# A two-layer hybrid decoder on eight cores: where down-projection pieces, weight casts and residual additions are put

### Which function is being tuned?

```python
for l in range(DEPTH):                                  # 2
    mod = silu(c) @ mod_w[l] + mod_b[l]
    sh1, sc1, g1, sh2, sc2, g2 = split(mod, 6)
    h = rms_norm(x, mix_pre_g[l]) * (1.0 + sc1) + sh1
    z_a, z_b, z_c = split(h @ w_in[l], [768, 1536])
    y_a = spatial_gating(gelu(z_a), ...)                # u * (tril(w_s) @ layer_norm(v) + b_s), chunks of 128
    y_b = conformer_conv(z_b, ...)                      # silu(layer_norm(depthwise conv of 31 taps of a * sigmoid(g)))
    y_c = multiscale_pool(z_c, ...)                     # trailing means over 2, 4, 8, 16, minus the token, a small matmul
    y = concatenate([rms_norm(y_a), rms_norm(y_b), rms_norm(y_c)]) @ w_out[l]
    x = x + g1 * rms_norm(y, mix_post_g[l])
    h = rms_norm(x, ffn_pre_g[l]) * (1.0 + sc2) + sh2
    u = causal_depthwise_conv(h @ ffn_up[l], ffn_conv_w[l], ffn_conv_b[l])   # 2 x 2816 columns, 3 taps
    ug, uv = split(u, 2)
    y = (gelu(ug) * uv) @ ffn_down[l]                   # 2816 -> 1024
    x = x + g2 * rms_norm(y, ffn_post_g[l])
```

### What was edited?

The early down pieces of the first two output blocks, four of eight matmuls each, become nine of two to four matmuls in j = 11 to 19, and the `post_m` products move from j = 12 to 15 to j = 12, 14, 16, 18; the squares after them move too. The statistic of the next tile comes after one more pair of down pieces. Layer 0's 19 cast jobs are given out as 1, 1, 2, 2, 4, 5, 4 over tiles 1 to 7, where before they were 3 in each of tiles 1 to 6 and 1 in tile 7. At the two layers' ends `add_f` runs on VectorE, right after each `post_f`; the loads of the next layer's tile 1 wait for one quarter each; in the last tile VectorE also adds the squares. In the first mixer tile of layer 1 the squares of tile 1, its statistic and its normalisation stand later in their engines' order. The counter of the additions has another name (`x_out` for `g_fx`). Lines around the hunks are cut.

```diff
@@ -35,18 +35,19 @@
 POSTJ = 11
 YFJ = 4
-YMJ = 12
-FPJ = 15
+YMJ = [12, 14, 16, 18]
+FPJ = [14, 16, 18, 20]
 XJ = 7
 SFJ = [11, 13, 15, 17]
...
 CASTJ = [6, 12, 19]
 KP = ((0, 8), (8, 16), (16, 22))
-EARLYJ = {11: (1, 0), 13: (0, 0), 18: (0, 1), 19: (1, 1)}
+EARLYJ = {11: (1, 0, 0, 8), 12: (0, 0, 0, 3), 13: (0, 0, 3, 6), 14: (0, 0, 6, 8), 15: (0, 1, 8, 11), 16: (0, 1, 11, 14),
+          17: (0, 1, 14, 16), 18: (1, 1, 8, 12), 19: (1, 1, 12, 16)}
 WSEQ = []
 for _j in range(NJ):
     WSEQ.append(("up", _j))
-    if _j in (11, 18):
+    if _j in (11, 15):
         WSEQ.append(("dn", 0, EARLYJ[_j][1]))
 WSEQ += [("dn", 0, 2)] + [("dn", pr, p) for pr in range(1, 4) for p in range(3)]
@@ -59,7 +60,7 @@
 
 def sums(kind, i):
-    return 4 if kind in ("post", "fpre") and i % NT == 0 else SUMS[kind]
+    return 4 if kind in ("post", "fpre") and i % NT == 0 or (kind, i) == ("fpost", L * NT - 1) else SUMS[kind]
 
 
@@ -155,6 +156,7 @@
 JOBS = [("up", b) for b in range(11)] + [("dn", b) for b in range(8)]
 JPT = -(-len(JOBS) // NT)
+FIRST = [0, 0, 1, 2, 4, 6, 10, 15, len(JOBS)]
 
 
@@ -376,7 +378,7 @@
     g_pow = sem("g_pow")
     x_add = sem("x_add")
-    g_fx = sem("g_fx")
+    x_out = sem("x_out")
 
     def ready(key):
@@ -502,7 +504,7 @@
                             mm = pe.matmul(out[:, 0:384], lhsT=HT[:, kc, tb * 128:(tb + 1) * 128], rhs=w[:, kc, :], start=kc == 0, stop=kc == 7)
                         mm.then_inc(p_ring, 1)
-                    if tb == (3 if i == 0 else 1) and t < NT - 1:
+                    if tb == (3 if t == 0 else 1) and t < NT - 1:
                         stat("pre", i + 1)
                     if tb == 2 and t > 0:
@@ -640,13 +642,13 @@
                         out_proj(l, i + 1, OUTJ.index(j))
                     if j in EARLYJ:
-                        m, p = EARLYJ[j]
-                        if p == 0:
+                        m, p, k0, k1 = EARLYJ[j]
+                        if k0 == 0:
                             if more:
                                 pe.wait_ge(*freed(("out", i + 1, 7 - m)))
                             if t > 0:
                                 pe.wait_ge(a_yf, 8 * (i - 1) + 7 + m)
-                        piece(i, m, p)
+                        piece(i, m, p, k0, k1)
                     if more and j == POSTJ:
                         stat("post", i + 1)
@@ -659,12 +661,12 @@
                 for m in (2, 3):
                     piece(i, m, 0)
+                for m in (2, 3):
+                    piece(i, m, 1)
                 if more:
                     stat("fpre", i + 1)
                 elif l + 1 < L:
                     stat("pre", i + 1)
-                for m in (2, 3):
-                    piece(i, m, 1)
                 for m in (0, 1):
                     piece(i, m, 2, 20, 22)
@@ -761,9 +763,6 @@
                 if l > 0 and t == 0:
                     rstd("fpost", i - 1)
-                    if more:
-                        for q in range(4):
-                            pre_square(i + 1, q)
                 act.wait_ge(g_halo, i + 1)
                 for c in range(2):
@@ -793,13 +792,16 @@
                         act.wait_ge(a_var, 2 * i + 1)
                         act.activation(out=VST[:, 4, :], in_=VST[:, 4, :], func=AF.Exp, scale=-0.5).then_inc(a_var, 1)
-                        if more and i > 0:
+                        if more and t > 0:
                             rstd("pre", i + 1)
                         if t > 0:
                             rstd("C", i - 1)
                             rstd("A", i - 1)
-                if i == 0:
-                    rstd("pre", 1)
+                if t == 0:
+                    if l > 0:
+                        for q in range(4):
+                            pre_square(i + 1, q)
+                    rstd("pre", i + 1)
                 act.wait_ge(v_vs, 2 * i + 2)
                 for c in range(3):
@@ -907,11 +909,11 @@
                     if more and j == POSTJ:
                         rstd("post", i + 1)
-                    if FPJ <= j < FPJ + 4:
+                    if j in FPJ:
                         if more:
-                            fpre_square(i + 1, j - FPJ)
+                            fpre_square(i + 1, FPJ.index(j))
                         elif l + 1 < L:
-                            pre_square(i + 1, j - FPJ)
+                            pre_square(i + 1, FPJ.index(j))
                 if more:
                     rstd("fpre", i + 1)
@@ -1086,6 +1088,11 @@
                                 in1=SS[:, n % 3, :].unsqueeze(1).broadcast_to([128, 2, T]), op=ALU.mult).then_inc(v_yf, 1)
 
+            def add_f(i, m):
+                b = x_load(2, i // NT, i % NT)[0]
+                v.wait_ge(v_yf, 4 * i + m + 1)
+                v.tensor_tensor(out=YF[:, 2 * m:2 * m + 2, :], in0=X[:, b, 2 * m:2 * m + 2, :], in1=YF[:, 2 * m:2 * m + 2, :], op=ALU.add).then_inc(x_out, 1)
+
             def post_m(i, m):
                 n = ST[("post", i)]
@@ -1098,6 +1105,7 @@
                     for m in range(4):
                         post_f(i - 1, m)
+                        add_f(i - 1, m)
                 v.wait_ge(*freed(("v", i, 3)))
                 v.tensor_reduce(out=VST[:, 0, :], in_=VVh, axis=AX.X, op=ALU.add).then_inc(v_vs, 1)
@@ -1117,14 +1125,15 @@
                 v.wait_ge(v_self, n)
                 v.tensor_tensor(out=VNh, in0=VVh, in1=VST[:, 5, :].unsqueeze(2).broadcast_to([128, 24, 64]), op=ALU.add).then_inc(v_vn, 1)
-                if t < NT - 1 and i > 0:
+                if 0 < t < NT - 1:
                     pre_norm(i + 1, 0)
                 gated(l, i, 2)
...
                     pool_weights(l)
                     sgu_bias()
-                    pre_norm(1, 0)
+                if t == 0:
+                    pre_norm(i + 1, 0)
                 if t > 0:
                     branch_scale(l, i - 1, "C")
@@ -1305,8 +1314,8 @@
                     if t > 0 and YFJ <= j < YFJ + 4:
                         post_f(i - 1, j - YFJ)
-                    if more and YMJ <= j < YMJ + 4:
-                        post_m(i + 1, j - YMJ)
+                    if more and j in YMJ:
+                        post_m(i + 1, YMJ.index(j))
                     if l + 1 < L and j < NJ:
                         for q in range(MQ):
@@ -1314,6 +1323,9 @@
                                 v.tensor_tensor(out=MOD[:, l + 1, s:s + 1], in0=SF[:, 0:1], in1=PV[:, l + 1, PV_MB + s:PV_MB + s + 1],
                                                 op=ALU.add).then_inc(v_mq, 1)
+                if i == L * NT - 1:
+                    for q in range(4):
+                        add_pair("fpost", i, q)
                 if l + 1 < L and not more:
                     v.wait_ge(v_mq, 48)
@@ -1395,6 +1407,7 @@
             for m in range(4):
                 post_f(L * NT - 1, m)
+                add_f(L * NT - 1, m)
 
         @block.gpsimd
@@ -1462,13 +1475,14 @@
 
             def cast_jobs(l, t, part, parts):
-                for job in JOBS[JPT * t:JPT * t + JPT][part::parts]:
+                jobs = JOBS[JPT * t:JPT * t + JPT] if l > 0 else JOBS[FIRST[t]:FIRST[t + 1]]
+                for job in jobs[part::parts]:
                     cast_job(l, job)
 
...
                 b = x_load(2, i // NT, i % NT)[0]
                 g.wait_ge(v_yf, 4 * i + m + 1)
-                g.tensor_tensor(out=YF[:, 2 * m:2 * m + 2, :], in0=X[:, b, 2 * m:2 * m + 2, :], in1=YF[:, 2 * m:2 * m + 2, :], op=ALU.add).then_inc(g_fx, 1)
+                g.tensor_tensor(out=YF[:, 2 * m:2 * m + 2, :], in0=X[:, b, 2 * m:2 * m + 2, :], in1=YF[:, 2 * m:2 * m + 2, :], op=ALU.add).then_inc(x_out, 1)
 
             def add_m(i, m):
@@ -1483,6 +1497,14 @@
                     g.wait_ge(v_ls, i + 1)
                 g.tensor_tensor(out=LS[:, 2 * k + 1, :], in0=LS[:, 2 * k, :], in1=NH[:], op=ALU.pow).then_inc(g_pow, 1)
+
+            def pool_sums(i):
+                for c in range(2):
+                    g.wait_ge(*freed(("z", i, c)))
+                g.wait_ge(g_halo, i + 1)
+                n = step(g.tensor_tensor(out=PA[:, :, 1:527], in0=ZC[:, :, 1:527], in1=ZC[:, :, 0:526], op=ALU.add))
+                g.wait_ge(g_self, n)
+                g.tensor_tensor(out=PB[:, :, 3:527], in0=PA[:, :, 3:527], in1=PA[:, :, 1:525], op=ALU.add).then_inc(g_pool, 1)
 
             def mixer_in(l, t):
@@ -1498,9 +1520,8 @@
                     step(g.memset(ZB[:, :, 0:15], 0.0))
                     g.memset(ZC[:, :, 0:15], 0.0).then_inc(g_halo, 1)
-                if l > 0 and t == 0:
-                    for m in range(4):
-                        add_f(i - 1, m)
+                if t == 0:
+                    pool_sums(i)
                 if t < NT - 1:
                     add_pairs("pre", i + 1, 0)
@@ -1510,13 +1531,9 @@
                     stage_mod(n)
                 if l == 0 and t > 0:
-                    cast_jobs(0, t - 1, 0, 2)
-                for c in range(2):
-                    g.wait_ge(*freed(("z", i, c)))
```

(35 more changed lines are left out.)

### What does the profiler show before the change?

The page is one execution under the profiler, slowest core; times in us unless marked ns, Lnnn a source line. Parts: engine busy times, 40 slices in busy tenths (PEclk is TensorE's granted clock), DMA queues, the critical chain, the costliest instruction groups (busy, mean ns, idle before and its releaser), DMA issues.

```text
span 3212.5 us, 52724 instructions; the slowest of 8 cores (3184.5 to 3212.5 us)
## 1 busy us (share of the span) xinstructions
PE 2744.9 (85%) x14852; PEld 1319.2 (41%) x14852; DVE 2189.6 (68%) x3701; ACT 1877.0 (58%) x2845; POOL 1495.9 (47%) x1025
## 2 busy tenths in 40 slices
PE   3746874999999999999976888589999999999996
PEld 1423362444444444444433445334444444444432
DVE  2846845768677686866757886376868677687673
ACT  2534624675757667576535663367675766767652
POOL 2523521447465564755544552024546455464543
PEclk9979966999999999999998997689999999999998
DMA  9789465578696776856933214724545455454542
GB/s 184 135 142 151 104 144 173 135 185 216 173 226 187 209 182 194 215 168 188 237 95 124 74 43 107 217 82 153 182 155 176 162 176 177 159 182 147 172 156 100
DMA packets 170484, 512.80 MB, mean 160 GB/s; under 512 B 17680, under 2 KB 55440, under 8 KB 167696
## 3 DMA queue, kind: packets, MB, share of 16 engines
q1 hardware_dynamic: 149120, 437.81, 42.7%
q0 software_dynamic: 21088, 71.62, 15.8%
HBM read 524.36 MB, written 91.37 MB: 192 GB/s over the span
## 4 chain that ended last, share of the span: by engine, by line
PE 56%; DVE 12%; ACT 10%; issue 8%; DMA 6%; SPq 3%; POOL 3%; another core or an unknown queue 2%; DVEq 0%; ACTq 0%; POOLq 0%
PE P L628 28%; PE P L604 10%; PE P L580 6%; PE P L503 4%; DVE R L1299 2%; DMA R<-down_b 2%; ACT R L874 2%; DVE R L1093 2%; DMA R<-taps_b 1%; DVE X L1003 1%; PE P L488 1%; DMA X<-x_fm 1%; DVE R L1065 1%; PE P L515 1%
## 5 line engine op out<-in xcount | busy, mean ns | idle before, releaser
L628 PE MATMUL P<-R 128*128 128x512 bf16 x5632 | 1279.7, 382 | 87.8 <-DVE R L1302 57.8
L628 PEld LDWEIGHTS P<-R 128*128 128x128 bf16 x5632 | 544.8, 98 | 770.1 <-issue 144.3
L890 ACT ACTIVATE R<-P,PV 128x510 f32<-128x510 f32 x704 | 541.0, 775 | 522.3 <-PE P L628 483.3
L1553 POOL TENSOR_TENSOR R<-R 128x512 bf16<-128x512 f32 x352 | 452.9, 1287 | 693.5 <-ACT R L895 683.2
L604 PE MATMUL P<-R 128*128 128x512 bf16 x2816 | 623.7, 379 | 6.9 <-DMA R<-down_b 6.9
L1302 DVE SCALAR_TENSOR_TENSOR R<-P,PV,R 128x510 f32<-128x510 f32 x704 | 526.6, 748 | 75.4 <-DVE R L1299 2.7
L1299 DVE SCALAR_TENSOR_TENSOR R<-P,PV,R 128x511 f32<-128x511 f32 x704 | 527.7, 750 | 50.3 <-DVE R L1294 1.1
L1419 POOL TENSOR_TENSOR SQ<-SQ 128x1024 f32<-128x1024 f32 x120 | 298.2, 2485 | 513.3 <-ACT SQ L923 283.0
L604 PEld LDWEIGHTS P<-R 128*128 128x128 bf16 x2816 | 274.6, 98 | 338.7 <-issue 10.5
L1294 DVE SCALAR_TENSOR_TENSOR R<-P,PV,CORR 128x2 f32<-128x2 f32 x704 | 148.9, 211 | 285.8 <-ACT R L890 284.9
L580 PE MATMUL P<-R 128*128 128x512 bf16 x1024 | 243.4, 383 | 1.7 <-ACT R L820 1.7
(11 more groups left out here) (155 smaller groups left out, 3048.5 us busy)
## 6 DMA issues: line engine op xcount, KB each, us to landing
R<-up_b SPq DMA_DIRECT2D x352, 512.0 KB, 4.1
R<-down_b SPq DMA_DIRECT2D x128, 512.0 KB, 5.0
X<-x_fm SPq DMA_DIRECT2D x64, 512.0 KB, 14.1
X<-xs_s SPq DMA_DIRECT2D x64, 512.0 KB, 5.6
R<-down_b SPq DMA_DIRECT2D x64, 384.0 KB, 4.1
up_b<-up_c POOLq DMA_DIRECT2D x22, 1024.0 KB, 15.0
xs_s<-R SPq DMA_DIRECT2D x32, 512.0 KB, 11.0
out_fm<-R SPq DMA_DIRECT2D x32, 512.0 KB, 6.8
```

What stands on the lines that cost most here:

```text
L628: mm = pe.matmul(P[:, 2 * (j % 2) + g, :], lhsT=WU[s][:, kc, g * 128:(g + 1) * 128], rhs=HTF[:, kc, :], start=kc == 0, stop=kc == 7)
L890: act.activation(out=ACC[:, n % 3, g, 2:T], in_=P[:, 2 * (j % 2) + g, 2:T], func=AF.Identity, scale=PV[:, l, PV_FW + 88 + jj:PV_FW + 89 + ...
L1553: g.tensor_tensor(out=AT[:, j - 1, :], in0=ACC[:, k % 3, 0, :], in1=ACC[:, k % 3, 1, :], op=ALU.mult).then_inc(g_at, 1)
```

### What were the times without the change?

| what | us |
|---|---|
| three timed runs | 3523.1, 3339.9, 3216.1 (median 3339.9) |
| profiled execution, its time | 3214.0 |
| span of its slowest core; of all cores | 3212.5; 3184.5 to 3212.5 |
| TensorE matmuls busy | 2744.9 (85%) |
| VectorE, ScalarE, GpSimd busy | 2189.6 (68%), 1877.0 (58%), 1495.9 (47%) |
| up matmuls (L628), 5632 of them | 1279.7, mean 0.382 |
| down matmuls (L604), 2816 of them | 623.7, mean 0.379 |
| TensorE before L628 for VectorE's L1302, over the span | 57.8 |
| busy share of the DMA engines, stretches of 30 us from 160 to 340 | 1.05, 0.99, 0.60, 0.92, 0.97, 0.58 |

### What was predicted before the run?

TensorE was taken to set the pace in the ConvFFN tiles. From 3216 us, 30 (ConvFFN tiles), 15 (layer boundary), 15 (casts) and 3 us (end) come off, 63 us, plus a few for low clock: 3150 us, range 3110 to 3195 us.

### Did it help?

The edit cost 4.0% of the run time.

The changed kernel is slower: 1.0402 times the time before, with a 95% interval of 1.0362 to 1.0442. Its profiled execution took 3338.5 us against 3214.0 us. Some executions of either kernel, 3523.1 and 3339.9 us of the one before among them, were disturbed by a lower clock on part of the chip; the ratio leaves such ones out.

The account below looks back on a forecast made before the run.

Parts of the forecast that it names:

- Most of the 4.8 us that TensorE waits for VectorE's tap in a tile should go, 30 us from the ConvFFN tiles: ConvFFN tiles: spread products and early down matmuls remove most of the wait in layer 1's seven such tiles; about 30 us.
- the row that the forecast used: Profile row of TensorE's waits for the second VectorE tap in a ConvFFN tile, 4.8 us per tile.
- 15 us at the boundary of the layers: Between the layers: loads follow their own additions, gate and value matmuls precede tile 1's statistic; 15 us.
- the 28 us: Between the layers: TensorE stands 28 us for tile 1's sum of squares, whose loads start after all products and additions.
- 15 us from casts given out later in layer 0: Layer 0's mixer: gaps of 39.73 and 22.61 us, loads behind casts; 15 us gained after some cost to tap loads.
- 3 us at the end: End of the kernel: additions on VectorE give 3 us.
- The way to the other side, 3230 us: Casts of tiles 6 and 7 grow the convolution some 50 us, VectorE's additions cancel TensorE's gain: 3230 us; no own chance.
- Low clock spared: Whole kernel: idle that vanishes also spares time at low clock, a few microseconds more.

### Why was the prediction wrong?

The forecast was 3150 us (3110 to 3195 us), 2% faster, and the kernel came out 4% slower, at 3338.5 us against 3214.0 us.

**The main cause: the early down pieces keep their weights in the five-slot ring until one step before the load that needs the slot is used.** Up and down weights share five slots, and each load waits until the fifth load before it has been used up. Before, the second early down weights stood behind step 18's up weights in the order of loads, and the fifth load after them was a down weight needed only behind step 21. In the changed kernel they stand behind step 15's and are released in step 19, and the fifth load after them is the up weight of step 20. So the transfer has no lead. Before, step 20's up weights were issued 16.2 us ahead of their use in a tile of layer 1 and landed after 4.3 us. Now they are issued 4.02 us ahead of it: TensorE waits 4.16 us and then runs two steps in 8.75 us instead of 7.07. It waits 3.5 to 5.3 us at that step in all 16 tiles. The first early down weights, released in step 14 instead of 13, likewise hold back the second ones, needed in step 15, and the up weight queued behind them. (The first of the nine early pieces is whole, with eight matmuls; the other eight have two to four.)

With the pieces and their load order put back alone the kernel fell from 3338.5 to 3227.4 us. With the statistic's place put back as well it took 3184.8 us. From there, cutting only the second pieces again, with their early load, cost 98 us (3282.4 us), and cutting only the first 8.5 us (3193.3 us), which is hardly more than the runs spread. The changed kernel with whole pieces but the same loads and releases took 3381.2 us, so the cutting itself is not what costs.

**The second cause: the next tile's statistic comes one pair of down pieces later.** In layer 1 it stands 22.9 us ahead of the next tile's first up matmul instead of 26.3 us, and the chain of ScalarE and VectorE work behind it runs into the new tile. At step 2 TensorE then stands 3.91 us instead of 0.91 us, and its step takes 5.30 us instead of 3.61. The forecast did not name this edit. Putting the statistic back alone gave 3289.2 us, 49 us less; with the pieces back as well it is worth 43 us.

Point by point:

- **Most of the 4.8 us that TensorE waits for VectorE's tap in a tile should go, 30 us from the ConvFFN tiles.** This step failed, by sign and size: the ConvFFN tiles lost 162.7 us. The forecast counted only matmuls and VectorE work per step and took the weights to be there whenever a step began. It never asked when a slot comes free, though the diff moved the load order. The short waits at steps 15 to 18 of a tile of layer 1 did go, from 4.3 to 0.7 us; the fifth wait of the row that the forecast used stands at step 2, outside the crowded steps. Even without the two causes above little is left of the 30 us. With pieces and statistic back, and the next tile's residual products and squares still spread over even steps, the waits for the tap are 18.3 us shorter over the span, but the statistic waits some 18 us in all for GpSimd's later sum of the squares. A tile of layer 1 takes 134.9 us against 135.4 before: half a microsecond, not 4.
- **15 us at the boundary of the layers.** Right in mechanism, a little smaller: the stretch from layer 1's first mixer matmul to its first up matmul went from 449.0 to 438.9 us, 10.1 us. The first load is issued 2.6 us after the first product starts instead of 13.6 us, but a wait of 11.05 us for VectorE stands where part of the 28 us was.
- **15 us from casts given out later in layer 0.** Right in size: 558.9 to 544.6 us, 14.3 us. The last mixer tile's gate matmuls start 38.9 us earlier (359.79 against 398.72 us), and the convolution gives 24.6 us back: TensorE waits 40.3 us for taps there instead of 15.9 us. So the net figure came from two larger ones, and no run put the casts back alone.
- **3 us at the end.** Mis-sized: the stretch behind the last down matmul shrank from 31.8 to 17.8 us. The statistic and its root are 3.4 us faster (8.2 us from the last down matmul to the first product, now 4.8), products and additions 3.5 us (13.4 us, now 9.95). The other 7.2 us lie behind the last addition. In the trace before, the program ends with a closing instruction of GpSimd's:

```profile
3197.89 4.38 POOLq L429
```

  The row shows its first 4.38 us, up to the end of the last addition; the instruction lasts until 3212.24 us. That is 9.97 us behind GpSimd's last addition and 7.3 us behind the landing of the last output (3204.98 us). In the changed kernel it again ends 9.97 us behind GpSimd's last work, but that is at 3303.3 us, long before the end. The forecast had no term for it.
- **The way to the other side, 3230 us.** It was looked for in the casts and in VectorE's added work. The taps did wait longer, but inside the gain above; the loss came from an order of loads that the forecast did not look at.
- **Low clock spared.** The reverse happened: the lower clock follows the new waits. The granted clock of a stretch before the first wait and of those behind the two waits (busy us of PE, PEld, DVE, ACT, POOL, then clock, DMA share, GB/s):

```profile
2500.00:2568.00 68.00, 66.82 (x309) 29.87 (x308) 57.91 (x106) 42.97 (x62) 43.98 (x26) 1.00 0.48 160
2572.60:2576.00 3.40, 3.32 (x11) 1.31 (x12) 0.00 (x0) 0.53 (x1) 1.54 (x1) 0.66 0.95 330
...
2624.30:2627.00 2.70, 2.69 (x8) 1.03 (x9) 2.46 (x6) 1.45 (x3) 1.26 (x1) 0.61 0.03 6
```

After 68 us at a clock of 1.00 (2.4 GHz) a stand of about 4 us is followed by 0.66 and 0.61, mostly the 1.2 GHz level; that is the 1.7 us that each of the two waits costs on top. The Trainium skill (TensorE: Matmul & The Clock Gate, section "What's actually happening") says that the throttled clock is the resting state and that activity releases it; the trace agrees.

### What carries over to other kernels?

When work that holds a buffer of a ring is spread over more steps, write down for each load which release it waits for and in which step its data are needed; the steps between are its lead, and they must cover the transfer. Check this whenever the order of loads changes, even if the matmuls per step come out better balanced. And a short statistic that starts a long chain on other engines belongs as early as its inputs allow: 3.45 us of delay here cost 3.4 us of waiting and 1.7 us of low clock in each of 12 tiles. In exchange it had only spared the statistic a wait of up to 1.4 us for GpSimd's last sum, whose squares had been moved to later steps.

### What did the runs show of the hardware?

- The same hold cost more in layer 0 than in layer 1: with only the second pieces cut a tile of layer 0 grew by 8.7 us (140.0 to 148.7) and one of layer 1 by 4.4 us (134.9 to 139.3). The load for step 20 is not the difference, since it landed in 3.3 to 4.8 us in layer 0 and in 3.2 to 4.5 us in layer 1. The second early down weights took 4.1 to 14.1 us to land in layer 0 and 3.6 to 4.4 us in layer 1, and the waits for them at step 15 (up to 7.1 us) stand in layer 0 alone. Layer 0's tiles share the DMA engines with layer 1's casts; that this is the reason was only argued.
- VectorE's product over 1024 elements took 1.22 us where GpSimd was idle and up to 2.96 us while GpSimd worked on the pooling sums (the product at 1757.42 us beside GpSimd's work from 1757.00 us on), so moving additions to VectorE did not remove all of the shared stretch.
- GpSimd's closing instruction ends 9.97 us behind its last work in both traces. The end of the program took 14.0 us less although only 6.9 us of work was saved; the rest is that tail, which the changed kernel has passed long before its last output.
